# One linear-attention stage: its last head pair filled with output products, its scan without the product of keys and inverse, and its VectorE order changed

**Trace summary.** The page is one execution under the profiler, slowest core; times in us unless marked ns, Lnnn a source line. Parts: engine busy times, 40 slices in busy tenths (PEclk is TensorE's granted clock), DMA queues, the critical chain, the costliest instruction groups (busy, mean ns, idle before and its releaser), DMA issues. The chain is left out here.

```text
span 2470.8 us, 45054 instructions
## 1 busy us (share of the span) xinstructions
PE 2028.3 (82%) x17415; PEld 1369.8 (55%) x17415; DVE 781.0 (32%) x1927; ACT 513.8 (21%) x1115; POOL 130.1 (5%) x159
## 2 busy tenths in 40 slices
PE   5999999995897677777766889999948687777677
PEld 3466665664644666666653445554447575666443
DVE  1455455663102422222212235550052122222122
ACT  4333323333102000000004223330020000000031
POOL 1221022222000000000001000000000000000010
PEclk8999999998798899998888999999979899888778
DMA  3722332310423599999994111105039999999731
GB/s 89 84 65 62 74 74 49 74 49 4 147 107 139 202 421 423 424 424 423 424 412 169 37 54 32 31 22 199 10 153 386 420 421 424 424 424 423 303 138 43
DMA packets 192796, 511.78 MB, mean 207 GB/s; under 512 B 67521, under 2 KB 134977, under 8 KB 175937
## 3 DMA queue, kind: packets, MB, share of 16 engines
q1 hardware_dynamic: 165632, 485.14, 52.2%
q10 hardware_dynamic: 24768, 16.94, 2.1%
q0 software_dynamic: 2304, 8.39, 1.0%
HBM read 485.60 MB, written 24.81 MB: 207 GB/s over the span
## 5 line engine op out<-in xcount | busy, mean ns | idle before, releaser
L499 PE MATMUL bank<-w_ring,big 128*32 128x128 f32 x8064 | 300.0, 311 | 171.7 <-DMA w_ring<-in_moe_w_down 159.2
L499 PEld LDWEIGHTS bank<-w_ring,big 128*32 128x32 f32 x8064 | 262.2, 125 | 224.7 <-DMA w_ring<-in_moe_w_down 144.8
L1669 PE MATMUL bank<-hT,w_ring 128*128 128x512 f32 x768 | 343.6, 598 | 0.0
L483 PE MATMUL bank<-big 128*128 128x128 f32 x2048 | 283.0, 296 | 31.7 <-DVE dest_now L432 31.7
L483 PEld LDWEIGHTS bank<-big 128*128 128x128 f32 x2048 | 259.7, 206 | 61.0 <-DVE dest_now L432 32.5
L555 DVE TENSOR_TENSOR um<-bank,half 128x128 f32<-128x128 f32 x128 | 37.3, 291 | 632.4 <-ACT sg L590 632.4
L1669 PEld LDWEIGHTS bank<-hT,w_ring 128*128 128x128 f32 x768 | 142.9, 191 | 160.7 <-issue 159.5
L1323 PE MATMUL bank<-w_ring,big 128*128 128x512 f32 x512 | 224.8, 602 | 6.9 <-PEq L1592 5.9
L516 PE MATMUL bank<-w_ring,hTe 128*32 128x256 f32 x2016 | 136.6, 389 | 46.4 <-DVE hTe L567 46.4
L1323 PEld LDWEIGHTS bank<-w_ring,big 128*128 128x128 f32 x512 | 98.8, 193 | 132.9 <-issue 132.9
L594 ACT ACTIVATE y<-bank 128x256 f32<-128x256 f32 x128 | 49.1, 383 | 439.0 <-PE bank L516 431.9
(11 more groups left out here) (306 smaller groups left out, 2403.8 us busy)
## 6 DMA issues: line engine op xcount, KB each, us to landing
w_ring<-in_moe_w_gate_up SPq DMA_DIRECT2D x127, 2048.0 KB, 23.8
w_ring<-in_moe_w_down SPq DMA_DIRECT2D x127, 1024.0 KB, 24.0
rows_out<-y ACTq DMA_DIRECT2D x516, 32.0 KB, 5.6
w_ring<-in_gdn_w_in SPq DMA_DIRECT2D x16, 1024.0 KB, 6.8
w_ring<-in_gdn_w_in SPq DMA_DIRECT2D x16, 512.0 KB, 4.8
w_ring<-in_ple_w_gate SPq DMA_DIRECT2D x2, 4096.0 KB, 12.2
w_ring<-in_gdn_w_out SPq DMA_DIRECT2D x12, 512.0 KB, 8.9
w_ring<-in_mla_w_out SPq DMA_DIRECT2D x12, 512.0 KB, 8.2
```

The lines of the kernel that those rows point to most:

```text
L483: last = pe.matmul(g.bank[k // 4][:, P * (k % 4):P * (k % 4 + 1)], dealt(g.xn[:, t, :])[:, k, :], m.sel[:, t, :], start=t == 0, stop=t == ...
L499: last = pe.matmul(g.bank[2 + j][32 * q:32 * q + 32, 0:P].rearrange("p (h c) -> p h c", h=2), m.xT[side][:, k, SLOTS * i:SLOTS * (i + 1)], ...
L1669: last = pe.matmul(g.bank[PROJ[tile]][:, :], weights(tile)[:, k, :], g.hT[:, k, :], start=k == 0, stop=k == KD - 1)
```

**Starting point.**

| what | value |
|---|---|
| time before | 2480.61 us, median of 3 runs (2473.63 to 2480.99) |
| profiled execution | 2472.57 us, span 2470.8 us |
| TensorE matmul busy | 2028.3 us (82%) |
| TensorE weight load busy | 1369.8 us (55%) |
| VectorE busy | 781.0 us (32%) |
| ScalarE busy | 513.8 us (21%) |
| GpSimd busy | 130.1 us (5%) |
| input projections (L1669), 768 half products | 343.6 us busy |
| output products (L1323), 512 half products in two layers | 224.8 us busy |
| mean granted TensorE clock | 0.914 |

**Task.**

```python
h = rms_norm(x, norm_mix_g[i])
x = x + gated_deltanet(h, ...)            # layer 0; layer 1 has latent attention
x = x + hierarchical_moe(rms_norm(x), ...)
...
# gated_deltanet
proj = h @ w_in
qkv = silu(causal_depthwise_conv(proj[..., :o1], conv_w))
o = chunk_gated_delta_rule(l2_normalize(q), l2_normalize(k), v, g, beta)
o = rms_norm(o, norm_g) * silu(z)
return o.reshape(b, s, GDN_V_WIDTH) @ w_out
...
# chunk_gated_delta_rule
kk = einsum('bhnid,bhnjd->bhnij', k_beta, k) * decay
lower = where(strict, kk, 0) + eye(c)
rhs = concatenate([v * beta, k_beta * exp(g)])
u, w = split(triangular_solve(lower, rhs))
...
def step(state, inp):
    v_new = u_c - w_c @ state
    o = q_c @ state + a_c @ v_new
    state = state * ge + k_c^T @ v_new
```

**Change tried.** In the last pair the fill slots hold 48 output products: heads 0 to 5 of all eight output tiles, whose sums VectorE adds to x while the pair is worked on; the output stage then starts at head 6. The weights of these heads are loaded into the buffer of the projection weights, and the rows of the four next heads after the fill has been used up. The product of T with the keys is gone: each chunk after the first multiplies its keys with the state, VectorE forms beta v minus beta exp(g) times that, and TensorE multiplies T with the result. The key-query product goes to bank 5. VectorE forms the decayed matrix with beta ahead of the key-key product, the masking moves to GpSimd ahead of the products, and the gating of the pair before comes later. ScalarE writes the silu of the gate straight to the head's place in the output array, copies the convolution weights, and does one silu and two squares between the chunks of the scan. In the first pair the sums of squares come ahead of the gate's projections.

```diff
@@ -1286,18 +1286,21 @@
 EARLY = 4
-def early_rows(g, buf):
-    return g.w[:, buf, 0:EARLY * D].rearrange("p (s d) -> p s d", d=D)
-def load_early_rows(sp, g, buf, w_dram, signal):
-    sp.dma_start(early_rows(g, buf), w_dram[0:EARLY * P, :].rearrange("(s p) d -> p s d", p=P)).then_inc(signal, 16)
-def stage_out(nc, g, tag, w_dram, early, early_in, sync_work=None):
-    NS = HEADS - EARLY
+AHEAD = 6
+def early_rows(g, buf, n=EARLY):
+    return g.w[:, buf, 0:n * D].rearrange("p (s d) -> p s d", d=D)
+def load_early_rows(sp, g, buf, w_dram, signal, frm=0, n=EARLY):
+    sp.dma_start(early_rows(g, buf, n), w_dram[frm * P:(frm + n) * P, :].rearrange("(s p) d -> p s d", p=P)).then_inc(signal, 16)
+def stage_out(nc, g, tag, w_dram, early, early_in, done, sync_work=None):
+    NS = HEADS - EARLY - done
     slots = g.w[:, 2:4, :].rearrange("p n (s d) -> p (n s) d", d=D)
     w_in = [g.sem(f"{tag}_w_in{i}") for i in range(NS)]
     squares = g.sem(tag + "_squares")
@@ -1307,7 +1310,7 @@
         @block.sync
         def _(sp):
             for k in range(NS):
-                head = EARLY + k
+                head = done + EARLY + k
                 sp.dma_start(slots[:, k, :], w_dram[head * P:(head + 1) * P, :]).then_inc(w_in[k], 16)
             if sync_work:
                 sp.wait_ge(used, EARLY)
@@ -1315,13 +1318,14 @@
         @block.tensor
         def _(pe):
-            for k in range(HEADS):
-                w = early_rows(g, early)[:, k, :] if k < EARLY else slots[:, k - EARLY, :]
-                pe.wait_ge(early_in if k < EARLY else w_in[k - EARLY], 16)
+            for k in range(done, HEADS):
+                at = k - done
+                w = early_rows(g, early)[:, at, :] if at < EARLY else slots[:, at - EARLY, :]
+                pe.wait_ge(early_in if at < EARLY else w_in[at - EARLY], 16)
                 for t in range(T):
                     for n in range(2):
                         last = pe.matmul(g.bank[2 * t + n][:, :], oT[:, k, t * P:(t + 1) * P],
-                                         w[:, 512 * n:512 * (n + 1)], start=k == 0, stop=k == HEADS - 1)
+                                         w[:, 512 * n:512 * (n + 1)], start=k == done, stop=k == HEADS - 1)
                         if k == HEADS - 1:
                             last.then_inc(mm, 1)
                 if k < HEADS - 1:
@@ -1524,7 +1526,7 @@
         done(dve, put(BETA, s.bt))
         done(dve, put(G, s.Gc))
         done(dve, dve.tensor_scalar(s.tab[:, :, NBETA, :], s.tab[:, :, BETA, :], -1.0, None, ALU.mult))
-        done(dve, dve.tensor_tensor(s.tab[:, :, BEG, :], s.bt.rearrange("p t h -> p h t"),
+        done(dve, dve.tensor_tensor(s.tab[:, :, NBEG, :], s.tab[:, :, NBETA, :],
                                s.eGc.rearrange("p t h -> p h t"), ALU.mult))
...
     FILL = [8, 8, 20] + [2] * (2 * NL)
     PROJ = (0, 1, 4, 6, 0, 1)
+    OUT = (0, 1, 4, 6, 0, 1, 0, 1)
+    OUT_AFTER = (0, 0, 0, 0, 1, 2, 5, 6)
+    assert sum(FILL) == 2 * T * AHEAD
@@ -1644,8 +1649,11 @@
                     decay_rows(it + 1)
                 inverses(it)
                 zero_rows(sp, m, it)
-            sp.wait_ge(S["projected"], 6 * K_HEADS)
-            load_early_rows(sp, g, 1, a["gdn_w_out"][0], early_in)
+                if it < LAST:
+                    sp.wait_ge(S["projected"], 6 * K_HEADS)
+                    load_early_rows(sp, g, 1, a["gdn_w_out"][0], S["ahead_in"], 0, AHEAD)
+            sp.wait_ge(S["ahead_product"], 2 * T)
+            load_early_rows(sp, g, 1, a["gdn_w_out"][0], early_in, AHEAD)
@@ -1682,6 +1690,27 @@
             def flat(v):
                 return v.rearrange("p t i -> p (t i)")
+            def output_ahead(o, k):
+                t, n = o // 2, o % 2
+                if k == 0:
+                    if o == 0:
+                        pe.wait_ge(S["ahead_in"], 16)
+                        wait(pe, "o_gated", 2, AHEAD // 2 - 1, 2)
+                    if o < 2:
+                        wait(pe, "z_next", 2, LAST, o + 1)
+                    elif o == 2:
+                        wait(pe, "k_nat", 1, LAST, 1)
+                    elif o == 3:
+                        wait(pe, "A", 2, LAST, 2)
+                    else:
+                        pe.wait_ge(S["ahead_added"], OUT_AFTER[o])
+                last = pe.matmul(g.bank[OUT[o]][:, :], oT.rearrange("p h t i -> p h (t i)")[:, k, t * P:(t + 1) * P],
+                                 early_rows(g, 1, AHEAD)[:, k, 512 * n:512 * (n + 1)], start=k == 0, stop=k == AHEAD - 1)
+                if k == AHEAD - 1:
+                    last.then_inc(S["ahead_product"], 1)
             def norms_sums(n):
                 for i in range(2):
@@ -1696,9 +1725,11 @@
                 def fill(slot):
-                    if more:
-                        for step in range(sum(FILL[:slot]), sum(FILL[:slot + 1])):
+                    for step in range(sum(FILL[:slot]), sum(FILL[:slot + 1])):
+                        if more:
                             project(n, step // KD, (step % KD,))
+                        else:
+                            output_ahead(step // AHEAD, step % AHEAD)
                 fill(0)
                 for i in range(2):
@@ -1711,8 +1742,7 @@
                     wait(pe, "o_normed", 2, it - 1, 2)
                 each(bank[4], s.kT, None, True).then_inc(S["k_turned"], 1)
                 each(bank[6], s.kT, s.kT).then_inc(S["kk"], 1)
-                wait(pe, "v_beta", 2, it, 1)
-                each(bank[2], s.kT, s.qT).then_inc(S["kq"], 1)
+                each(bank[5], s.kT, s.qT).then_inc(S["kq"], 1)
@@ -1724,14 +1754,15 @@
                         if li == 0:
                             wait(pe, "norms", 4, it, i + 1)
                             if i == 0:
-                                wait(pe, "QKT_raw", 2, it, 2)
-                            else:
-                                wait(pe, "v_beta", 2, it, 2)
+                                wait(pe, "QKT", 2, it, 2)
...
                                 if more:
                                     wait(pe, "conv_step", 12, n, 3 * (3 + i))
+                                else:
+                                    pe.wait_ge(S["ahead_added"], 3 + i)
@@ -1750,35 +1781,36 @@
                         last.then_inc(S["YT"], 1)
                     fill(4 + 2 * li)
-                for i in range(2):
-                    wait(pe, "TT", 2 + 2 * NL, it, 2 * NL + i + 1)
-                    wait(pe, "k_beta", 2, it, i + 1)
-                    each(bank[2 + i], s.kbg[i], s.TT[i]).then_inc(S["w_product"], 1)
                 for c in range(T):
+                    if c > 0:
+                        for i in range(2):
+                            wait(pe, "state", 6, it, 2 * (c - 1) + i + 1)
+                            pe.matmul(bank[5 + 2 * i][:, 1, :], s.kT[:, c, :], s.S[i][:, :], start=True, stop=True)\
+                                .then_inc(S["k_state"], 1)
+                        for i in range(2):
+                            pe.matmul(bank[4 + 2 * i][:, c, :], s.S[i][:, :], s.qin[i][:, c, :], start=True, stop=False)
                     for i in range(2):
                         if c == 0:
-                            wait(pe, "w_neg", 2, it, i + 1)
+                            wait(pe, "TT", 2 + 2 * NL, it, 2 * NL + i + 1)
+                            rhs = s.vb[i]
                         else:
-                            wait(pe, "v_new", 8, it, 2 * (c - 1) + i + 1)
-                        last = pe.matmul(bank[2 + i][:, c, :], s.TT[i][:, c, :], s.vb[i][:, c, :], start=True, stop=c == 0)
-                        if c > 0:
-                            wait(pe, "state", 6, it, 2 * (c - 1) + i + 1)
-                            last = pe.matmul(bank[2 + i][:, c, :], s.W[i][:, c, :], s.S[i][:, :], start=False, stop=True)
-                        last.then_inc(S["v_product"], 1)
+                            wait(pe, "residual", 6, it, 2 * (c - 1) + i + 1)
+                            rhs = s.r[i]
+                        pe.matmul(bank[2 + i][:, c, :], s.TT[i][:, c, :], rhs[:, c, :], start=True, stop=True)\
+                            .then_inc(S["v_product"], 1)
+                    if c == 0:
+                        wait(pe, "q_in", 2, it, 2)
+                        wait(pe, "QKT", 2, it, 2)
+                        wait(pe, "k_out", 2, it, 2)
+                        wait(pe, "T", 2 * NL, it, 2 * NL)
                     for i in range(2):
-                        if c == 0:
-                            wait(pe, "q_in", 2, it, i + 1)
-                            wait(pe, "QKT", 2, it, i + 1)
-                            wait(pe, "k_out", 2, it, i + 1)
-                            wait(pe, "T", 2 * NL, it, 2 * (NL - 1) + i + 1)
-                        if c > 0:
-                            pe.matmul(bank[4 + 2 * i][:, c, :], s.S[i][:, :], s.qin[i][:, c, :], start=True, stop=False)
                         wait(pe, "v_new", 8, it, 2 * c + i + 1)
```

(148 more changed lines are left out.)

5 lines of the change are left out of this document (2 added, 3 removed).

**Estimate beforehand.** TensorE was taken to bound a steady lap, but to be partly idle in the last pair's. Terms 41 + 6.6 - 2 - 2.5 gave 43 us less, from 2480.6 to 2437 us, range 2426 to 2449.

**After the run.** The kernel now needs 1.6% less time.

The changed kernel takes 2441.0 us, the median of four executions (2435.65 to 2442.89), against 2480.8 us before. The ratio is 0.9841, with a 95% interval from 0.9814 to 0.9867: 39.8 us less. The profiled execution took 2435.65 us. These are the lines of its page that answer to the table before: the span, the busy times, and the groups of the input projections (now L1677) and of the output products that are left to the output stages (L1327, 416 half products instead of 512).

The account below looks back on a forecast made before the run.

Parts of the forecast that it names:

- the shorter output stage: Output stage: 48 of its 128 products, about 0.86 us each, move into the last pair's lap, so it loses about 41 us.
- The price of the filled lap: Last pair: its lap becomes a steady one, 2 us longer, plus 2.5 us for VectorE adds that fill and first state await.
- The scan: Each pair: without T times keys but with a longer chain, about 9.9 us instead of 10.73, 0.8 us less.
- the strongest way to a slower kernel: New scans: gaps halve TensorE's clock some 10 us after each, scans 1 us longer, about 2490 us; chance of slower 0.02.
- the 6.6 us: All eight pairs: total saving expected from the shorter scans, at 0.8 us in each pair.
- the new orders on VectorE, ScalarE and GpSimd: Delta stage: reordered work on these engines falls where TensorE has fill to do, so it was given no gain or loss.
- Passed on whole: Expert stage: it starts when output, norm and routing are done, so the whole 43 us saving reaches the kernel's time.

**Why the prediction was right, and where a step of it failed.**

The forecast was 2437 us, 43 us less, in a range of 2426 to 2449; it came out at 2441.0 us, 39.8 us less than 2480.8.

**The main cause: output products in the last pair's empty slots.** Before, TensorE waited 22.5 us in the last pair for the small solve on VectorE and its way through DRAM, and ran its inverse at half clock after that: busy 40.86 of 68.88 us at a mean clock of 0.68. The kernel before, first level of the inverse:

```profile
620.35 3.67 PE L1740 MATMUL bank<-w_ring 128*128 128x64 f32 x16 [22.52 <-DVE w_ring L1590]
```

The change puts 48 of the 128 output products there. The output stage fell from 113.00 to 71.85 us, and the filled lap took 71.33 us. With this part of the change alone, on the kernel before, the time fell by 41.3 us (ratio 0.984, 0.9819 to 0.9861), as much as with the whole change; taken out of the changed kernel, the same part was worth 27 us (2468.0 against 2441.0). So it is the main cause whichever way it is tested, and the step of the forecast that gave the shorter output stage about 41 us held within 0.2 us in the trace. The Trainium skill, FP8 and Floating Point Precision, TensorE Precision Notes, says that true fp32 takes four passes through the array; by that, 512 columns at 2.4 GHz are an estimate of 0.853 us a product, and the trace agrees: 28 of them in 24.20 us, 0.864 us.

**The price of the filled lap.** The forecast was 2 us for a lap that becomes a steady one and 2.5 us for VectorE's adds. It was 3.5 us with the fill alone (80.19 against 76.68 us from the norm sums before the last pair to the output stage). The only wait for an add on TensorE is this one, 1.1 us behind the first products of the inverse, where bank 0 is needed again (the changed kernel; it is the same with the fill alone):

```profile
625.81 1.98 PE L1709 MATMUL bank<-w_ring,big 128*128 128x512 f32 x4 [1.11 <-DVE x_res L1987]
```

The term was a us too large. What the forecast did not see is that the unfilled lap isn't 68.9 us each time: the kernel before took 76.68 us from the norm sums to the output stage in one trace and 80.69 us in another, as half clock lasted longer; the filled ones took 79.78 and 79.80 us. Behind the 22.5 us wait TensorE had been busy almost without a gap for 18 us in the first, and behind one of 23.2 us for 27 us in the second, before the clock was back at 2.4 GHz. The Trainium skill, TensorE: Matmul & The Clock Gate, Part 1: The HAM clock gate, says that the half clock is the default state which activity releases, and that the number of slow matmuls differs between runs of one kernel; the traces agree on both, with these numbers. With the fill the lap has clock 1.00, and its two traces show no such spread.

**The scan.** The forecast gave a chain of about 2.8 us for two interleaved heads, a scan of 9.9 us instead of 10.73, and 0.8 us less in each pair. The trace has 2.72 us, 9.89 us and 0.83 us: the lap fell from 70.84 to 70.01 us. The product of T with the keys cost TensorE 1.78 us, and its removal gave less than half of that, because the chunks now wait for a longer chain: they follow each other at 2.72 us, and at 2.27 us before, with the same number of products. TensorE's clock stayed at 1.00 through the laps, so the strongest way to a slower kernel, a clock lowered by the scan's gaps, did not come about. Over the whole stage the 6.6 us came too: with the fill and with the gate's silus ahead in both, it took 613.47 us from the first projection to the output stage with the new scan and orders and 620.32 us with the old ones. But these two kernels' times are 14.0 us apart (2425.7 and 2439.7), and without the fill it is 22 us (2458.9 and 2481.0): the new scan and orders came with a further gain that lies outside their stage and for which the forecast had no term.

**The step that failed: the new orders on VectorE, ScalarE and GpSimd "act where TensorE has fill to do, so I give them nothing".** That holds in the loop and not in the first pair. There ScalarE now does the gate's two silus behind the decay's exponentials, and these wait for the decay rows to come from DRAM (read issued at 80.62 us, landed 10.7 us later) and for VectorE: ScalarE stood for 10.80 us. Banks 0 and 1 hold the gate's projections until the silus have read them, and the next pair's first projections need these banks. TensorE waited 7.23 us, then ran 16 half products in 9.38 us instead of 7.03 us, at a mean clock of 0.75. ScalarE and TensorE there:

```profile
92.13 1.23 ACT L2047 ACTIVATE w_ring<-w_ring 128x512 f32<-128x512 f32 x2 [10.80 <-DVE w_ring L1981]
```

```profile
96.46 9.38 PE L1677 MATMUL bank<-hT,w_ring 128*128 128x512 f32 x16 [7.23 <-ACT big L2034]
```

From the first projection to the value transposes it took 62.71 us in one trace and 66.94 us in the other, instead of 53.61 us: 9 to 13 us lost. With the two silus put back ahead the kernel took 2425.7 us, 15.3 us less than the changed one, and the distance was 53.27 us. The 9 to 13 us lost are more than the 6.6 us that eight shorter scans give, which agrees with the change as a whole being no faster than its fill alone (2441.0 against 2439.7 us).

**The closeness of the number is in part luck.** With the loss in the first pair in its sum, the same reasoning would have forecast 30 to 34 us less, and 39.8 came. What made up for it was not foreseen either: in the mean of the two traces of each kernel, everything behind the first layer's experts is 5.9 us shorter, and the unfilled last pair was 2 us longer than in the one trace that the forecast was made from; the stretch with the router, 3.0 us longer, goes the other way.

**"Passed on whole".** The experts began 30.1 and 36.6 us earlier, comparing the first traces and the second ones, so the output stage's 41 us reached them less what the first pair and the filled lap lost. Two things outside the stage moved the sum. The router's products took 13.27 us in the profiled execution and 7.34 us in a second trace of the same kernel, so this 5.9 us is the execution's. And in the combine stage of the first layer TensorE stands for 1.9 us within eight matmuls of one line, with nothing it waits for in the profile, in both traces of the kernel before and in that of the kernel before with the fill alone; it does not in the five traces of kernels with the new scan. First the kernel before, then the changed one:

```profile
1315.50 0.87 PE L751 MATMUL bank<-ident,w_ring 128*128 128x128 f32 x3 [5.71 <-PEq L626]
...
1318.28 1.33 PE L751 MATMUL bank<-ident,w_ring 128*128 128x128 f32 x5 [1.91 <-issue]
```

```profile
1286.81 1.94 PE L751 MATMUL bank<-ident,w_ring 128*128 128x128 f32 x8 [5.71 <-PEq L626]
```

From there to the first product of the next large stage it takes 35.4 us with the stop (1315.50 to 1350.89) and 32.1 us without (1286.81 to 1318.94; 33.2 us at most in the five). The same three traces have longer stops of this kind in a pass of the experts, the second trace of the kernel before in two passes, and the five have none:

```profile
1969.53 1.92 PE L499 MATMUL bank<-w_ring,big 128*32 128x128 f32 x29 [7.44 <-issue]
1974.75 2.35 PE L499 MATMUL bank<-w_ring,big 128*32 128x128 f32 x35 [3.29 <-issue]
```

Much of such a stop seems to be made up for, since this line stands idle for 159.2 us in all for weights to arrive: the first layer's experts took 495.49 us in the trace with the two stops there and 493.34 us in the other, both of the kernel before. What causes the stops was not tested.

**What stays open.** With the fill undone the kernel took 2468.0 us, 13 us less than before, while in its trace the output stage began at 664.80 us, between the 660.26 and 665.92 us of the two traces of the kernel before; with the silus first as well, 2458.9 us. The trace of the former puts the difference behind the experts' start, 1638.0 us against 1648.6 and 1651.0. About 3 us of that is the combine stage. The rest lies in stages whose code is the same, which differ by some us between two traces of one kernel (for the changed one 1641.8 and 1648.0 us). In these two kernels TensorE's wait in the unfilled last pair was 19.6 and 19.7 us and not 22.5 and 23.2, but half clock lasted 27 us or more behind it, and the pair took 77.7 and 77.5 us, against 76.68 and 80.69 before. So the effects of the parts do not add up to better than about 14 us: the fill gave 41 us on the old scan, 27 us on the new one as changed (2468.0 to 2441.0) and 33 us with the silus first (2458.9 to 2425.7).

**What to carry to other kernels.**

The last turn of a software pipeline has no next turn to fill its waits; look there for work of the following stage whose inputs are ready, and price the move by the stage that it shortens. When an in-order engine's work is moved behind something that waits for a transfer, check the first turn by itself: here the transfer was issued only as the engine came to the wait for it, and took 10.7 us, although the loop's laps show no loss. An operation taken off the busiest engine is worth less than its duration when it is replaced by links in a serial chain.

**What the runs showed of the hardware that was not expected.**

Behind a wait of some 20 us in the last pair TensorE kept half clock through 18 us (one trace of the kernel before) and 27 to 28 us (the other, and both traces of the changed kernel without its fill) of matmuls with hardly a gap; the filled lap, which has no such wait, had clock 1.00 throughout. The router's products met half clock in one execution and not in another of the same kernel, 13.27 against 7.34 us. And TensorE stood for 1.9 us in the middle of straight code, and for about 7 and 3 to 4 us within a pass of the experts, waiting for nothing that the profile shows, in the three traces with the old scan and in none of the five with the new one.
